# Loading the first chunk of x and the two B tiles as four interleaved pieces on two DMA queues

## The edit

The first chunk of x comes in four pieces of two `k`, issued by SyncE. The two B tiles come in four pieces as well, each with two `k` of both tiles side by side, issued by ScalarE at the start of its program; dt's weights follow them in ScalarE's queue. ScalarE and VectorE split a piece of both B tiles with one instruction each. TensorE makes chunk 0 of B0 and B1 together, piece by piece, in the order hi·hi, lo·hi, hi·lo within a piece; all of dt's products of chunk 0 stand behind the fourth piece. VectorE makes dt's weights ready behind the four pieces, where it made them first. The sum of each product has the same terms in another order.

```diff
         eng.dma_start(prm[:], params).then_inc(prm_in, 16)
-        eng.dma_start(wdt_raw[:], w_dt).then_inc(wdt_in, 16)
-        load_half(0, 0)
-        load_x(0, 0)
-        load_half(0, 1)
-        load_x(0, 1)
-        load_half(1, 0)
-        load_half(1, 1)
+        for p in range(KD // 2):
+            ks = slice(2 * p, 2 * p + 2)
+            eng.dma_start(x_in[0][:, ks, :], x_chunks[0][:, ks, :]).then_inc(x_piece_in[p], 16)
         for c in (1, 2):
             for h in range(2):
                 load_x(c, h)
...
     @block.scalar
+        for p in range(KD // 2):
+            src = w_tiles[0:GROUPS, :, 2 * P * p:2 * P * (p + 1)].rearrange("b p c -> p b c")
+            eng.dma_start(first_part(w_raw, p), src).then_inc(first_in[p], 16)
+        eng.dma_start(wdt_raw[:], w_dt).then_inc(wdt_in, 16)
...
-        head_half(0, 0)
-        eng.wait_ge(prm_in, 16)
-        head_in(0, range(4))
-        head_half(0, 1)
-        head_in(0, range(4, KD))
-        head_half(1, 0)
-        head_half(1, 1)
+        def head_part(p):
+            eng.wait_ge(first_in[p], 16)
+            act(first_part(w_hi, p), first_part(w_raw, p), ACT.Copy).then_inc(first_hi, 1)
+
+        for p in range(KD // 2):
+            head_part(p)
+            if p == 0:
+                eng.wait_ge(prm_in, 16)
+            head_in(0, (2 * p, 2 * p + 1))
...
     @block.tensor
+        def first_products(p):
+            ks = (2 * p, 2 * p + 1)
+            a, w, _ = CH[0]
+            dst = {b: ps[:, LQ[("B", b), 0], 0:w] for b in range(GROUPS)}
+            eng.wait_ge(first_hi, p + 1)
+            for k in ks:
+                eng.wait_ge(hhi_done, k + 1)
+                for b in range(GROUPS):
+                    mm(dst[b], stationary(w_hi, ("B", b), k), h_hi[:, k, a:a + w], start=(k == 0), stop=False)
+            eng.wait_ge(first_lo, p + 1)
+            for k in ks:
+                for b in range(GROUPS):
+                    mm(dst[b], stationary(w_lo, ("B", b), k), h_hi[:, k, a:a + w], start=False, stop=False)
+            for k in ks:
+                eng.wait_ge(h_ready, k + 1)
+                for b in range(GROUPS):
+                    last = mm(dst[b], stationary(w_hi, ("B", b), k), h_lo[:, k, a:a + w], start=False, stop=(k == KD - 1))
+                    if k == KD - 1:
+                        last.then_inc(l_done, 1)
...
-        for half in (range(KD // 2), range(KD // 2, KD)):
-            dt_chunk(0, half)
-            long_chunk(B0, 0, half)
-        long_chunk(B1, 0)
+        for p in range(KD // 2):
+            first_products(p)
+        dt_chunk(0)
         dt_chunk(1)
         stats(0)
         long_chunk(B0, 1)
...
     @block.vector
-        eng.wait_ge(wdt_in, 16)
-        after()
-        eng.tensor_tensor(wdt[:, :, 0:HEADS], wdt_raw[:], prm_col("pre_g", 0, KD).unsqueeze(2).broadcast_to([P, KD, HEADS]),
-                          ALU.mult).then_inc(wdt_ready, 1)
-        for h in range(2):
-            rest_half(0, h)
-            rest_in(0, range(4 * h, 4 * h + 4))
-        for h in range(2):
-            rest_half(1, h)
+        for p in range(KD // 2):
+            rest_part(p)
+            rest_in(0, (2 * p, 2 * p + 1))
+        eng.wait_ge(wdt_in, 16)
+        after()
+        eng.tensor_tensor(wdt[:, :, 0:HEADS], wdt_raw[:], prm_col("pre_g", 0, KD).unsqueeze(2).broadcast_to([P, KD, HEADS]),
+                          ALU.mult).then_inc(wdt_ready, 1)
         split[0] = 2
         evac_dt(0)
```

More of the change, by code:

```diff
@@ L72 @@
 SI = {t: i for i, t in enumerate(SHORT)}
-SPLIT = [t for t, tile in enumerate(TILES) if tile[0] not in HALO]
+SPLIT = [t for t, tile in enumerate(TILES) if tile[0] not in HALO and tile[0] != "B"]
 POOL_LO = set()
@@ L195, in hybrid_mixer_kernel @@
     prm_in, wdt_in, x_own_in, pg_in = map(sem, ("prm_in", "wdt_in", "x_own_in", "pg_in"))
-    x_half_in = [sem(f"x_half_in{i}") for i in range(6)]
+    x_piece_in = [sem(f"x_piece_in{p}") for p in range(KD // 2)]
+    x_half_in = {(c, h): sem(f"x_half_in{c}{h}") for c in (1, 2) for h in range(2)}
     w_in = [sem(f"w_in{s}") for s in range(SLOTS)]
     more_in = [sem(f"more_in{j}") for j in range(len(MORE))]
-    first_in = [sem(f"first_in{t}") for t in range(2)]
+    first_in = [sem(f"first_in{p}") for p in range(KD // 2)]
     first_hi, first_lo = map(sem, ("first_hi", "first_lo"))
@@ L236, in loaded @@
     def loaded(t):
-        return (more_in[MORE[t]], 16) if t in MORE else (w_in[slot(t)], 16 * (turn_of(t) // SLOTS + 1))
+        return (more_in[MORE[t]], 16) if t in MORE else (w_in[slot(t)], 16 * (turn_of(t) // SLOTS + (slot(t) >= GROUPS)))
     def free_for(t):
@@ L270, in used, with stationary, first_part, x_in_for @@
         return q_done, UNIT_TILES.index(TILES[t]) + 1
+    def stationary(w, tile, k):
+        return w[:, slot(TI[tile]), k * P:(k + 1) * P]
+    def first_part(w, p):
+        return w[:, 0:GROUPS, 2 * P * p:2 * P * (p + 1)]
+    def x_in_for(c, k):
+        return x_half_in[c, k // (KD // 2)] if c else x_piece_in[k // 2]
     def short_bank(item):
@@ L304, in load_x @@
             ks = slice(KD // 2 * h, KD // 2 * (h + 1))
[L305 to L309, removed]
+            eng.dma_start(x_in[c][:, ks, :], x_chunks[c][:, ks, :]).then_inc(x_half_in[c, h], 16)
         eng.dma_start(prm[:], params).then_inc(prm_in, 16)
-        eng.dma_start(wdt_raw[:], w_dt).then_inc(wdt_in, 16)
-        load_half(0, 0)
-        load_x(0, 0)
-        load_half(0, 1)
-        load_x(0, 1)
-        load_half(1, 0)
-        load_half(1, 1)
+        for p in range(KD // 2):
+            ks = slice(2 * p, 2 * p + 2)
+            eng.dma_start(x_in[0][:, ks, :], x_chunks[0][:, ks, :]).then_inc(x_piece_in[p], 16)
         for c in (1, 2):
@@ L353, in square_sum @@
                 for h in range(2):
-                    eng.wait_ge(x_half_in[2 * c + h], 16)
+                    eng.wait_ge(x_half_in[c, h], 16)
                 a = PREFIX - (KC - 1) - CH[2][0]
@@ L436, in head_in @@
             for k in ks:
-                if k % (KD // 2) == 0:
-                    eng.wait_ge(x_half_in[2 * c + k // (KD // 2)], 16)
+                if k % (KD // 2 if c else 2) == 0:
+                    eng.wait_ge(x_in_for(c, k), 16)
                 act(h_hi[:, k, a:a + w], x_in[c][:, k, :], ACT.Copy, scale=prm_col("pre_g", k)).then_inc(hhi_done, 1)
@@ L677, in _, with products @@
         mm = eng.matmul
[L679 to L685, removed]
+        def products(tile, dst, a, w, first_chunk=None):
+            for k in range(KD):
                 if first_chunk is not None:
                     eng.wait_ge(h_ready, KD * first_chunk + k + 1)
-                hi, lo = w_hi[:, s, k * P:(k + 1) * P], w_lo[:, s, k * P:(k + 1) * P]
+                hi, lo = stationary(w_hi, tile, k), stationary(w_lo, tile, k)
                 mm(dst, hi, h_hi[:, k, a:a + w], start=(k == 0), stop=False)
@@ L693, in products, with long_chunk @@
             return last
-        def long_chunk(tile, q, ks=range(KD)):
+        def first_products(p):
[17 more added lines that the diff above has]
+                        last.then_inc(l_done, 1)
+        def long_chunk(tile, q):
             t, n = TI[tile], LQ[tile, q]
-            if q == 0 and t > 1:
+            if q == 0:
                 eng.wait_ge(*lo_ready(t))
@@ L704, in long_chunk @@
             bank = n if tile[0] == "B" else n % 3
-            last = products(slot(t), ps[:, bank, 0:w], a, w, t if q == 0 and t < 2 else None, q if t == 0 else None, ks)
-            if ks[-1] == KD - 1:
-                last.then_inc(l_done, 1)
+            products(tile, ps[:, bank, 0:w], a, w, q if t == 0 else None).then_inc(l_done, 1)
         def halo_tile(tile):
             t = TI[tile]
-            eng.wait_ge(w_in[slot(t)], 16 * (t // SLOTS + 1))
+            eng.wait_ge(*loaded(t))
             if tile[0] == "cm":
@@ L771, in dt_chunk @@
             for k in ks:
-                if k % 4 == 0:
-                    eng.wait_ge(x_half_in[2 * c + k // 4], 16)
+                if k % (4 if c else 2) == 0:
+                    eng.wait_ge(x_in_for(c, k), 16)
                 rows = slice(DTW * (k % 4), DTW * (k % 4 + 1))
@@ L1120, in evac_dt, with rest_part @@
             eng.tensor_copy(dt_cm[:, a:a + w], ps[:, bS, 0:w]).then_inc(dtc_evac, 1)
[L1122 to L1127, removed]
+        def rest_part(p):
+            eng.wait_ge(first_hi, p + 1)
+            eng.tensor_tensor(first_part(w_lo, p), first_part(w_raw, p), first_part(w_hi, p).bitcast(F32), ALU.subtract).then_inc(first_lo, 1)
+        for p in range(KD // 2):
+            rest_part(p)
+            rest_in(0, (2 * p, 2 * p + 1))
         eng.wait_ge(wdt_in, 16)
```

## The computation

```python
def rmsnorm(x, g):
    y = x * rsqrt(mean(x * x, axis=-1) + NORM_EPS)
    return y * g

h = rmsnorm(x, pre_g)                      # (tokens, 1024)
proj = einsum('bld,dn->bln', h, w_in)      # B, C, x, z, dt, gates ...
(..., b_bm, b_cm, b_dt, ...) = split(proj)
dt = softplus(b_dt + dt_bias)
```

## Baseline

| what | before |
|---|---|
| median of 3 runs | 269.72 us (269.6 to 269.98) |
| profiled execution: its time, span of its slowest core | 270.52 us, 268.8 us |
| TensorE busy | 254.3 us (95%) |
| VectorE busy | 221.4 us (82%) |
| ScalarE busy | 135.1 us (50%) |
| GpSimd busy | 20.5 us (8%) |
| mean granted TensorE clock, by core | 0.983 to 0.993 |
| DMA moved | 39.87 MB, mean 148 GB/s |

### Its profile

One profiled execution on the slowest core, in us unless ns is written; L12 is line 12 of the kernel. 1 busy time (PEld: TensorE's weight loads), 2 busy tenths in 40 slices (PEclk: granted clock), 3 DMA queues, 4 the chain that ended last, 5 costly groups with the idle time before them and its releaser, 6 DMA issues.

```text
span 268.8 us, 4379 instructions; the slowest of 8 cores (265.9 to 268.8 us)
## 1 busy us (share of the span) xinstructions
PE 254.3 (95%) x1685; PEld 234.6 (87%) x1685; DVE 221.4 (82%) x449; ACT 135.1 (50%) x200; POOL 20.5 (8%) x30
## 2 busy tenths in 40 slices
PE   6399999999999999999999999999999999998891
PEld 6288788999999999999999989988998997886681
DVE  1497976998899957896598799799897778989973
ACT  2597471772698531301304425425344188789843
POOL 3024340000000000000000000000000000022303
PEclk9689999999999999999999999999999999999999
DMA  5999523404510560264075058038029025999902
GB/s 87 329 311 342 223 80 92 145 2 154 168 71 1 160 203 30 79 174 142 0 215 179 0 146 246 0 105 287 0 86 282 24 74 143 316 308 329 288 34 78
DMA packets 11508, 39.87 MB, mean 148 GB/s; under 512 B 1248, under 2 KB 1504, under 8 KB 11488
## 3 DMA queue, kind: packets, MB, share of 16 engines
q1 hardware_dynamic: 11488, 39.60, 48.0%
HBM read 39.07 MB, written 0.52 MB: 147 GB/s over the span
## 4 chain that ended last, share of the span: by engine, by line
PE 73%; DVE 14%; DMA 7%; ACT 3%; issue 1%; SPq 0%; DVEq 0%; ACTq 0%
PE ps L720 13%; PE ps L692 11%; PE ps L691 11%; PE ps L690 11%; PE ps L886 5%; DMA w_raw<-w_tiles 4%; DVE h_lo L1056 4%; DMA x_in<-x_chunk 3%; PE ps L734 3%; PE ps L735 3%; PE ps L736 3%; PE ps L872 3%; DVE x_in L1066 2%; ACT x_in L447 2%; DVE x_in L1063 2%; DVE w_lo L1048 1%
## 5 line engine op out<-in xcount | busy, mean ns | idle before, releaser
L690 PE MATMUL ps<-h_hi,w_hi 128*128 128x346 f32 (+4 forms) x240 | 80.2, 334 | 0.1
L692 PE MATMUL ps<-h_hi,w_lo 128*128 128x346 f32 (+4 forms) x240 | 77.8, 324 | 0.0
L691 PE MATMUL ps<-h_lo,w_hi 128*128 128x346 f32 (+4 forms) x240 | 77.7, 324 | 0.0
L1048 DVE TENSOR_TENSOR w_lo<-w_raw,w_hi 128x1024 fp32r<-128x1024 f32 x42 | 50.7, 1230 | 8.4 <-ACT w_hi L430 8.4
L690 PEld LDWEIGHTS ps<-h_hi,w_hi 128*128 128x128 f32 x240 | 45.8, 191 | 2.0 <-issue 1.6
L692 PEld LDWEIGHTS ps<-h_hi,w_lo 128*128 128x128 f32 x240 | 45.8, 191 | 0.4
L691 PEld LDWEIGHTS ps<-h_lo,w_hi 128*128 128x128 f32 x240 | 45.9, 191 | 0.3
L430 ACT ACTIVATE w_hi<-w_raw 128x1024 fp32r<-128x1024 f32 x42 | 42.3, 1048 | 2.3 <-DMA w_raw<-w_tiles 2.2
L504 ACT ACTIVATE xs<-xr,prm 128x694 f32<-128x694 f32 (+1 forms) x16 | 13.1, 821 | 54.7 <-DVE xr L1088 54.7
L720 PE MATMUL ps<-h_own,w_raw 128*128 128x130 f32 (+2 forms) x288 | 37.3, 285 | 0.0
L720 PEld LDWEIGHTS ps<-h_own,w_raw 128*128 128x128 f32 x288 | 35.8, 190 | 0.0
(11 more groups left out here) (180 smaller groups left out, 349.9 us busy)
## 6 DMA issues: line engine op xcount, KB each, us to landing
w_raw<-w_tiles SPq DMA_DIRECT2D x60, 512.0 KB, 4.9
x_in<-x_chunk SPq DMA_DIRECT2D x2, 940.0 KB, 16.3
x_in<-x_chunk SPq DMA_DIRECT2D x2, 684.0 KB, 10.9
w_raw<-w_tiles SPq DMA_DIRECT2D x4, 256.0 KB, 9.0
more_raw<-w_tiles SPq DMA_DIRECT2D x2, 512.0 KB, 8.6
x_in<-x_chunk SPq DMA_DIRECT2D x2, 456.0 KB, 8.8
pg<-post_g SPq DMA_DIRECT2D x1, 512.0 KB, 7.4
x_tm<-x_own SPq DMA_DIRECT2D x1, 512.0 KB, 8.3
```

Of the source, the lines that this page charges most:

```text
L690: mm(dst, hi, h_hi[:, k, a:a + w], start=(k == 0), stop=False)
L691: mm(dst, hi, h_lo[:, k, a:a + w], start=False, stop=False)
L692: last = mm(dst, lo, h_hi[:, k, a:a + w], start=False, stop=(k == KD - 1))
L1048: eng.tensor_tensor(halves("lo", s), halves("raw", s), halves("hi", s).bitcast(F32), ALU.subtract).then_inc(wlo_dve, 1)
```

## A guess before measuring

TensorE, busy 95% of the span, was taken as the bound, beside a nearly equal chain on VectorE and ScalarE. Dt's delay carried to the statistics of chunk 2 gave 269.7 + 1.3 = 271.0 us, range 269.0 to 272.4.

## Measured

The kernel now needs 3.0% more time.

The changed kernel is slower: 278.17 us (277.74 to 278.64) beside 269.85 us (269.6 to 270.18) for the kernel before, ratio 1.0303 with a 95% interval of 1.0276 to 1.033.

What follows compares the result with a forecast made beforehand.

Steps and rivals of the forecast that it cites:

- dt stands behind 48 products: TensorE, chunk 0: dt's products, before done at 15.7 us, come behind all 48 and are done near 17.7 us.
- TensorE starts near 9.5 us and at half clock: Kernel start: first piece needs 625 KB, landing about 9.0 us, split of B 0.6; before, TensorE started at 10.74 us.
- the 48 products end near 17.0 us: TensorE, chunk 0: some 23 products at half clock to 14.3 us, then 25 in 2.7 us.
- Dt's own 16 products: TensorE, chunk 0, behind the 48 products: put at 0.7 us, so dt is done near 17.7 us.
- the end at 17.0 us would be 1.5 to 2 us earlier than before: TensorE, chunk 0: gain claimed for the end of the 48 products, about 1.5 to 2 us.
- eviction, join and sums take 3.9 us behind dt: VectorE, from dt's eviction to the next h_lo: 3.9 us as before, so ending at 21.6 us, 1.5 us later.
- the way from this h_lo to the statistics of chunk 2 keeps its length: Chain from the next h_lo at 21.6 us: reaches the statistics of chunk 2 near 44.2 instead of 42.81 us.
- nothing behind the statistics of chunk 2 takes the delay back: Rest of the kernel behind the statistics of chunk 2: no slack there, so 1.3 us is added to the time.
- The rival named in it: Kernel start: early pieces, TensorE starts before its clock falls, dt done by 15.2 us, 268.7 us; chance of faster 0.22.

## Review

### Why the prediction was right about the way and wrong about the size

The main cause: dt's products of chunk 0 release the squares, and they came 7 us late, so that the squares started at 21.37 us as a mean of the cores instead of 14.36 us. With dt put back early (the load of its weights, their making ready, and its products ahead of the fourth piece) the changed kernel took 273.0 instead of 278.2 us, though the fourth piece of B landed sooner there as well. With nothing but dt's products put last in the kernel before, that took 276.4 instead of 270.3 us. Point by point:

- That the change costs time because dt stands behind 48 products, and that the squares, sums and h_lo on ScalarE and VectorE carry the delay on: right.
- That TensorE starts near 9.5 us and at half clock: it started at 7.39 us on the slowest core, at full clock. The first pieces of B and of x were used at 5.13 and 6.77 us. The earlier start brought nothing, as the end of the products is set by the fourth piece.
- That the 48 products end near 17.0 us, counted from the start and the clock alone: this step failed. It took the pieces to follow faster than TensorE uses them. The fourth piece of B landed 12.2 to 14.4 us after its issue (at 15.67 us on the slowest core), TensorE stood 2.75 us for it, its clock fell in that wait, and the products ended at 19.7 us. Dt's own 16 products, put at 0.7 us, took 1.75 us at half clock (0.98 us at full clock). So they were done at 21.4 us and not at 17.7 us. Dt's weights landed only 15.1 to 16.8 us after issue, which had no term either; that held nothing up on the slowest core and 0.6 to 1.4 us on three others. With all first loads in one queue and dt still last, dt was done at 18.0 us as a mean of the cores and the kernel took 274.9 us: with dt last, the late loads are 3.3 us of the 8.3. With dt behind the second piece, one queue instead of two made 0.6 us. So the two prices are not two separate terms: the late loads cost because dt stood behind them.
- That the end at 17.0 us would be 1.5 to 2 us earlier than before: a slip, as the 48 products ended at 19.85 us in the kernel before, which makes it nearly 3 us. The sum does not use it.
- That eviction, join and sums take 3.9 us behind dt: right, 4.1 us from 21.47 us to the next h_lo.
- That the way from this h_lo to the statistics of chunk 2 keeps its length (21.6 to 44.2 us, 22.6 us): this step failed too on the slowest cores. It was 20.12 to 42.81, 22.7 us, before and 25.53 to 50.15, 24.6 us, after. The clock was at half there: a product of 342 columns took 0.285 us instead of 0.158, some 21 of them passed before it rose, and TensorE, not VectorE, led the chain. These 21 x 0.127 = 2.7 us lengthened the way by 1.8 us (24.6 against 22.8) and not by 2.7, as at full clock TensorE has some 0.9 us of waiting in it (cores 2 and 5 of the changed kernel). On the two cores whose clock was at 1.00 from 24 to 32 us the way took 22.8 us. The same showed with dt put last in the kernel before: 2.35 us of waiting, 0.50 in the window of 24 to 28 us, and 24.2 us for that way. Where dt came behind the second piece, the clock at 24 to 28 us was 1.00 on the slowest cores. The clock is a follower and not the head of the chain, though: with idle matmuls in the waits it was at 1.00 from 24 us on and the way took 22.8 us, and the kernel took 278.3 us all the same. The fourth piece happened to land 1.1 us later there, so how much of the loss is the clock's is not cleanly shown; 278.3 us less these 1.1 us, and less 1.0 us that this run lost behind the statistics of chunk 2, gives as an estimate 276.2 us, so some 2 us of the 8.3.
- Together on the slowest core: dt 3.7 us later than forecast, 0.2 us behind it, and 2.0 us from h_lo to statistics put these at 50.15 instead of 44.2 us.
- That nothing behind the statistics of chunk 2 takes the delay back: right, 226.0 us before and 226.2 us after.
- The range of 269.0 to 272.4 us had no case in which two queues make the last loads later. The rival named in it, that the pieces land so early that TensorE starts before its clock has fallen, came true in that condition on the slowest core: the clock was 1.00 from the start at 7.39 us until about 15.6 us. Its end did not: it had dt done by 15.2 us, and the fourth piece had not even landed then.

The last 1.3 us stay: with dt behind 24 products and the loads in one queue in order of need, the kernel took 271.6 us, ratio 1.0049. The squares then start 1.9 us later than in the kernel before, where 12 products stand ahead of dt. On four of its cores they waited last for the h_lo of the fourth piece and not for dt, so dt's place alone is not what is left. Whether the smaller pieces, their order or the products of B1 between them make up the rest wasn't tried.

### What to carry to other kernels

Before an instruction is moved to the end of a stage, ask which other engines it releases, not how long it takes itself: in the kernel before, 1 us of products moved to the end held up two other engines for 5 us, and TensorE's clock fell behind them. Loads that are wanted first belong ahead of later ones in the order of issue, and a second queue doesn't give them that order. An earlier start brought nothing here, as the last piece ended the stage.

### What the runs showed of the hardware

Two queues did not move the bytes faster. With both busy the DMA engines' share was 0.95 to 1.09 between 10 and 14 us and they moved 301 to 384 GB/s on the slowest core, as before the change (340 and 347 GB/s). The Trainium skill, "DMA: Bandwidth & Descriptors", section "Issuing engines are not separate DMA queues", says that loads from several issuing engines run on the same 16 DMA engines and interleave; the trace agrees, with the same share and rate under one queue and two.

A load's landing depended much on what was queued elsewhere. The four pieces of B were issued at the same times (0.8 to 2.3 us) in the changed kernel and with dt's weights moved to SyncE's queue, but the slowest landing took 12.2 to 14.4 us in the first and 10.4 to 11.5 us in the second (10.0 to 11.0 us in the two-queue run with dt behind the second piece, and 13.3 to 15.0 us in the run with idle matmuls, whose loads are those of the changed kernel). So two kernels with the same loads can lie 1 us apart, which is less than the 1.8 to 2.9 us that the smaller load made. Why 64 KB behind them should matter so is open. In one queue, each piece of B issued behind its piece of x, the slowest landing took 8.0 to 8.9 us.

The clock fell on the slowest core after TensorE had been busy 0.10 of 2 us (14 to 16 us), and it rose only at about 32.6 us, 6 us after it had gone back to unbroken work at 26.4 us; in the kernel before it rose about 4.9 us after the start at 10.74 us. Products of 342 columns came every 0.285 us at half clock and every 0.158 us at full clock. The Trainium skill, "TensorE: Matmul & The Clock Gate", section "Wait — 56ns, not 53.3ns?", puts the distance of two matmuls at columns over 1.2 GHz at the lower clock and at columns over 2.4 GHz plus about 2.5 ns at the higher one; for 342 columns that is, as an estimate, 0.285 us and 0.145 us. The trace agrees with the first; at full clock it shows 0.158 us, and the measurement decides.
